# Two feed-forward stages: seven block products summed in PSUM, in one order for all chunks

**Trace summary.** How to read it: one execution, slowest core, us unless ns; L and a number is a source line. 1 busy time by engine, 2 the same in 40 slices (tenths; PEclk the granted TensorE clock), 3 DMA queues, 4 the chain that set the end, 5 groups by cost and what they waited for, 6 DMA issues and landing times.

```text
span 2851.9 us, 33571 instructions
## 1 busy us (share of the span) xinstructions
PE 2714.8 (95%) x13446; PEld 2219.5 (78%) x13446; DVE 1665.9 (58%) x1991; ACT 868.1 (30%) x1326; POOL 1629.9 (57%) x1268
## 2 busy tenths in 40 slices
PE   7999998989999999999999999999996999998998
PEld 6989885878888878788887777887765777776887
DVE  4365637498878732535213444557588999995121
ACT  5354426231111111222113334235453122222132
POOL 3631311779888877755332110474148898995874
PEclk9999999999999999999999999999998999999999
DMA  5432330512222364435533233342111222225432
GB/s 209 163 119 89 104 126 23 177 67 75 88 89 74 107 218 155 141 73 115 146 93 78 69 110 137 124 133 74 49 70 59 74 73 76 74 91 190 162 135 109
DMA packets 184531, 309.36 MB, mean 108 GB/s; under 512 B 6981, under 2 KB 117936, under 8 KB 184376
## 3 DMA queue, kind: packets, MB, share of 16 engines
q1 hardware_dynamic: 133504, 206.06, 23.2%
q10 hardware_dynamic: 50871, 101.16, 10.0%
HBM read 232.18 MB, written 75.01 MB: 108 GB/s over the span
## 4 chain that ended last, share of the span: by engine, by line
PE 77%; DVE 17%; ACT 3%; issue 2%; POOL 1%; DMA 0%; ACTq 0%; DVEq 0%; POOLq 0%
PE PS L991 20%; PE PS L291 20%; PE PS L1005 17%; PE PS L1616 4%; PE PS L2686 3%; PE PS L1622 3%; DVE SC L1234 2%; PE PS L1673 2%; DVE SC L1231 2%; PE PS L2320 2%; DVE SC L1256 1%; PE PS L2362 1%; PE PS L2390 1%; PE PS L2378 1%; DVE WLf L1197 1%
## 5 line engine op out<-in xcount | busy, mean ns | idle before, releaser
L3383 POOL CAST WH<-raw 128x512 fp32r<-128x512 f32 (+1 forms) x240 | 179.1, 761 | 926.2 <-issue 712.9
L291 PE MATMUL PS<-UH,WH 128*128 128x512 f32 x1040 | 425.2, 409 | 8.8 <-DVE UL L739 3.7
L291 PE MATMUL PS<-UH,WL 128*128 128x512 f32 x1040 | 406.5, 391 | 0.0
L291 PE MATMUL PS<-UL,WH 128*128 128x512 f32 x1040 | 405.9, 390 | 0.0
L3387 POOL TENSOR_TENSOR WL<-raw,WH 128x512 fp32r<-128x512 f32 (+1 forms) x240 | 336.3, 1411 | 0.0
L991 PE MATMUL PS<-UH,WH 128*128 128x512 f32 x640 | 255.9, 400 | 50.7 <-DVEq L1277 28.5
L1453 POOL TENSOR_TENSOR WL<-WLf,WH 128x1024 fp32r<-128x1024 f32 (+1 forms) x120 | 293.1, 2456 | 0.0
L1482 POOL TENSOR_TENSOR WL<-raw,WH 128x512 fp32r<-128x512 f32 x176 | 268.0, 1532 | 0.0
L991 PE MATMUL PS<-UL,WH 128*128 128x512 f32 x640 | 254.5, 398 | 0.0
L991 PE MATMUL PS<-UH,WL 128*128 128x512 f32 x640 | 253.7, 396 | 0.0
L291 PEld LDWEIGHTS PS<-UH,WH 128*128 128x128 f32 x1040 | 195.5, 188 | 70.6 <-issue 19.4
(11 more groups left out here) (410 smaller groups left out, 6352.6 us busy)
## 6 DMA issues: line engine op xcount, KB each, us to landing
raw<-in_w_down SPq DMA_DIRECT2D x44, 1024.0 KB, 5.7
raw<-in_w_up SPq DMA_DIRECT2D x33, 1024.0 KB, 5.2
raw<-in_w_in SPq DMA_DIRECT2D x27, 1024.0 KB, 10.6
act_rows<-SC SPq DMA_DIRECT2D x22, 1024.0 KB, 4.7
ULf<-act_rows SPq DMA_DIRECT2D x28, 512.0 KB, 3.6
XTf<-xres ACTq DMA_DIRECT2D x6, 2048.0 KB, 14.4
raw<-in_w_gate SPq DMA_DIRECT2D x11, 1024.0 KB, 5.3
raw<-in_w_out SPq DMA_DIRECT2D x8, 1024.0 KB, 6.1
```

What stands on the lines that cost most here:

```text
L291: mm = pe.matmul(PS[:, banks[f], :], w[:, k, f * P:(f + 1) * P], u[:, k, half(h)], start=(k == 0 and j == 0), stop=(k == n_k - 1 and j == 2))
L3383: pool.tensor_copy(wh[slot][:, cols], raw[slot % 2][:, cols]).then_inc(hi_done[slot], 1)
```

**Timings so far.**

- median of three runs: 2852.81 us
- profiled execution: its time, its span: 2853.69 us, 2851.9 us
- TensorE busy in the span: 2714.8 us (95%)
- VectorE, ScalarE, GpSimd busy: 1665.9, 868.1, 1629.9 us
- chain that ended last: TensorE, VectorE, ScalarE: 77%, 17%, 3%
- block products, first stage, 623.4 to 1006.9 us: TensorE, VectorE, GpSimd busy: 383.5, 314.2, 334.1 us
- second stage, 2228 to 2581 us (353 us): TensorE, VectorE, GpSimd busy: 335.7, 323.7, 307.5 us
- TensorE at L991 waiting for VectorE at L1277 (release of the first banks): 28.5 us in 2 waits, longest 21.0
- TensorE at L991 waiting for VectorE at L1219 and at L1280: 22.2 us in 9 waits; 4.5 us in 1
- TensorE at L1005 waiting with no releaser named: 19.0 us in 2 waits, longest 13.3

**Reference program.**

```python
# first block: convolution on the gate alone
v = rmsnorm(h, norm_ffn_w[l])
gate = causal_depthwise_conv(v @ w_gate[l], conv_w[l], conv_b[l])
h = h + (jax.nn.silu(gate) * (v @ w_up[l])) @ w_down[l]
...
# second block: convolution on both halves
z = h @ w_up                      # (1024 tokens) x (2 * 2816)
zc = conv_w[2] * z + conv_w[1] * shift_right(z, 1) + conv_w[0] * shift_right(z, 2) + conv_b
g, u = zc[..., :D_FF], zc[..., D_FF:]
return (jax.nn.gelu(g, approximate=True) * u) @ w_down
```

**Modification.** The seven products are another Strassen variant, in the order 1, 5, 6, 3, 7, 2, 4 for every chunk. Product 6 is added by TensorE onto product 1 in the same bank, 7 and 4 onto that, and 3 onto product 5; ScalarE takes a snapshot (512 columns) of the bank after products 1, 5 and 6, and VectorE adds a snapshot to each of three banks, in PSUM. Gate chunks use banks 0 to 3, up chunks banks 4 to 7, and ScalarE and VectorE read the finished pairs from PSUM for the convolution. The weight sums are four operations of 512 columns, and GpSimd splits seven pieces of 512 (the first chunk's high parts go to ScalarE). The order of the input sums at the start, of SyncE's loads, and of the first loads and splits for the down product are changed with it; the second stage's residual is loaded in four parts.

```diff
-            PRODUCTS = ({2: 0, 5: 1, 3: 2, 4: 3, 1: 4, 6: 5, 7: 6}, {2: 2, 5: 3, 3: 0, 4: 1, 1: 7, 6: 4, 7: 5})
+            UNITS = (1, 5, 6, 3, 7, 2, 4)
+            SUMS = (5, 6, 3, 7)
+            BLOCK = {1: 2, 6: 2, 7: 2, 4: 2, 5: 1, 3: 1, 2: 0}
...
+            def product_of(self, pe, c, p):
+                which, j = c % 2, self.UNITS.index(p)
+                pe.wait_ge(*self.w_low(self.unit(c, j)))
+                if p == 1:
+                    pe.wait_ge(*self.pair_read(which, c // 2, 1))
+                elif p in (2, 5):
+                    pe.wait_ge(*self.pair_read(which, c // 2, 0))
+                if c == 0 and p in (5, 6, 7, 4):
+                    pe.wait_ge(*self.x_low((5, 6, 7, 4).index(p) + 1))
+                if p == 6:
+                    pe.wait_ge(*self.snapped(c, 1))
+                elif p == 3:
+                    pe.wait_ge(*self.snapped(c, 5))
+                elif p == 7:
+                    pe.wait_ge(*self.snapped(c, 6))
+                elif p == 4:
+                    pe.wait_ge(*self.combined(c, 22))
+                H, L = self.operand(WH, c, j), self.operand(WL, c, j)
+                for k in range(4):
+                    uh, ul = self.product_input(p, k)
+                    for i, (w, u) in enumerate(((H, uh), (H, ul), (L, uh))):
+                        mm = pe.matmul(PS[:, 4 * which + self.BLOCK[p], :], w[:, k, :], u, start=(p in (1, 2, 5) and k == 0 and i == 0), stop=(k == 3 and i == 2), skip_group_check=True)
+                mm.then_inc(self.m_full.sem, 1)
...
             # ScalarE
-                def copy(c): ...
+                def snap(c, p):
+                    if c >= 1 and p == 1:
+                        act.wait_ge(*self.comb(3 * c))
+                    act.wait_ge(*self.product(c, p))
+                    act.activation(self.snapshot(c, p), PS[:, 4 * (c % 2) + self.BLOCK[p], :], ACT.Copy).then_inc(self.snap.sem, 1)
...
+                for j in (0, 5, 6):
+                    weight_high(j)
+                input_high(0, joined(aH), joined(aLf))
+                for j in (1, 2, 3, 4):
+                    weight_high(j)
+                input_high(1, XTr[:, 4:8, half(1)], XT[:, 0:4, half(0)])
+                for f in self.halves(0):
+                    gate_tap(0, f)
+                for f in self.halves(0):
+                    gate(0, f)
+                up_taps(0)
+                input_high(2, UH[:, 0:4, half(1)], XT[:, 0:4, half(1)])
+                input_high(3, UL[:, 0:4, half(1)], XT[:, 4:8, half(0)])
                 for g in range(1, FG):
-                    copy(2 * g - 2)
-                    gate_taps(g)
-                    copy(2 * g - 1)
-                    gates(g)
-                    if self.second:
-                        ups(g)
+                    c = 2 * g - 2
+                    for p in (1, 5, 6):
+                        snap(c, p)
+                    gate_tap(g, 0)
+                    gate_tap(g, 1)
+                    snap(c + 1, 1)
+                    gate(g, 0)
+                    snap(c + 1, 5)
+                    snap(c + 1, 6)
+                    gate(g, 1)
+                    if g < FG - 1:
+                        up_taps(g)
...
             # VectorE
+                    dve.tensor_tensor(s1, a21, a22, ALU.add).then_inc(self.w_sum.sem, 1)
+                    dve.tensor_tensor(s2, s1, a11, ALU.subtract).then_inc(self.w_sum.sem, 1)
+                    dve.tensor_tensor(s4, a12, s2, ALU.subtract).then_inc(self.w_sum.sem, 1)
+                    dve.tensor_tensor(s3, a11, a21, ALU.subtract).then_inc(self.w_sum.sem, 1)
...
+                def combine(c, what):
+                    if what == 11:
+                        dve.wait_ge(*self.snapped(c, 1))
+                        dve.wait_ge(*self.product(c, 2))
+                        dve.tensor_tensor(block(0), block(0), self.snapshot(c, 1), ALU.add).then_inc(self.comb.sem, 1)
+                    elif what == 12:
+                        dve.wait_ge(*self.snapped(c, 6))
+                        dve.wait_ge(*self.product(c, 3))
+                        dve.tensor_tensor(block(1), block(1), self.snapshot(c, 6), ALU.add).then_inc(self.comb.sem, 1)
+                    else:
+                        dve.wait_ge(*self.pair_read(c % 2, c // 2, 1))
+                        dve.wait_ge(*self.snapped(c, 5))
+                        dve.wait_ge(*self.product(c, 7))
+                        dve.tensor_tensor(block(3), block(2), self.snapshot(c, 5), ALU.add).then_inc(self.comb.sem, 1)
...
+                for g in range(2, FG):
+                    c, more = 2 * g - 2, g + 1 < FG
+                    ups(g - 1, c + 1)
+                    for what in (12, 22, 11):
+                        combine(c, what)
+                    gate(g, 0)
+                    if more:
+                        weight_sums(c + 2)
+                    gate(g, 1)
+                    combine(c + 1, 12)
+                    combine(c + 1, 22)
+                    if not more:
+                        ring_low(0)
+                    combine(c + 1, 11)
+                ring_low(1)
+                ups(FG - 1)
...
             # GpSimd, chunk c, piece j
+                        pool.wait_ge(*self.operand_free(c, j))
+                        pool.tensor_copy(self.operand(WH, c, j), self.operand_raw(c, j)).then_inc(self.w_hi.sem, 1)
...
+                        pool.tensor_tensor(self.operand(WL, c, j), self.operand_raw(c, j), self.operand(WH, c, j).bitcast(F32), ALU.subtract)\
+                            .then_inc(self.w_low.sem, 1)
```

More of the change, by code:

```diff
@@ L883, in setup @@
                 self.d_full, self.y_full, self.y_free = s("d_full", self.CHUNKS - 3), s("y_full", 2 * KT), s("y_free", 2 * KT)
-                self.res = [s(f"res{h}", 16) for h in range(2)]
+                self.res = [s(f"res{h}", 32) for h in range(2)]
+                self.order = tuple((c, p) for c in range(2 * self.GROUPS) for p in self.UNITS)
+                self.snaps = [(c, p) for c, p in self.order if p in (1, 5, 6)]
                 release(self.seg + "_head", 0, self.g_full, 2, 0)
@@ L886, in setup, with product @@
                 release(self.seg + "_head", 1, self.u_full, 2, 0)
-                self.CG, self.CU = sc(0, 2 * T), sc(4 * T, 2 * T)
+                self.up = [sc(0, T), sc(T, T)]
                 self.g = [sc(2 * T, T), sc(3 * T, T)]
[L890 to L903, removed]
+            def product(self, c, p):
+                return self.m_full(self.order.index((c, p)) + 1)
@@ new lines, in snapped, with snapshot, combined, tokens_of @@
+            def snapped(self, c, p):
+                return self.snap(self.snaps.index((c, p)) + 1)
+            def snapshot(self, c, p):
+                slot = {1: 0, 5: 1, 6: 2}[p]
+                return sc(4 * T + slot * HALF, HALF)
+            def combined(self, c, what):
+                return self.comb(3 * c + (12, 22, 11).index(what) + 1)
+            def tokens_of(self, c, f):
+                return pair(2 * (c % 2) + f)
+            def halves(self, g):
+                return (1, 0) if g == 0 else (0, 1)
@@ new lines, in at, with pair_read, pair_full @@
+            def at(self, g, f):
+                return 2 * g + self.halves(g).index(f)
+            def pair_read(self, which, g, f):
+                n = self.at(g, f) + 1
+                return self.c2(n) if which == 0 else self.u2(n) if self.second else self.prod(n)
+            def pair_full(self, act, which, g, f):
+                if g == 0:
+                    act.wait_ge(*(self.u_full if which else self.g_full)(f + 1))
+                elif f == 0:
+                    act.wait_ge(*self.combined(2 * g - 2 + which, 11))
+                    act.wait_ge(*self.combined(2 * g - 2 + which, 12))
+                else:
+                    act.wait_ge(*self.product(2 * g - 2 + which, 4))
+                    act.wait_ge(*self.combined(2 * g - 2 + which, 22))
@@ new lines, in unit_order, with unit, operand, operand_raw @@
+            def unit_order(self, c):
+                return (0, 5, 6, 1, 2, 3, 4) if c == 0 else tuple(range(7))
+            def unit(self, c, j):
+                return 7 * c + self.unit_order(c).index(j) + 1
+            def operand(self, t, c, j):
+                at = self.BASE[c % 2] + j * 4 * P
+                return t[:, at:at + 4 * P].rearrange("p (k n) -> p k n", k=4)
+            def operand_raw(self, c, j):
+                src = raw[c % 2][:].rearrange("p (k n) -> p k n", k=KT)
+                p = self.UNITS[j]
+                return src[:, 0:4, 0:P] if p == 1 else src[:, 4:8, 0:P] if p == 2 else src[:, 4:8, P:CH] if p == 4 else self.operand(WLf, c, j)
@@ L905, in product_input, with operand_free @@
+            def operand_free(self, c, j):
+                if c == 1:
+                    return self.g_full(2) if j < 4 else self.u_full(2)
+                return self.product(c - 2, self.UNITS[j])
             def product_input(self, p, k):
```

(159 more changed lines are left out.)

229 lines of the change are left out of this document (71 added, 158 removed).

**Estimate beforehand.** The prediction took TensorE to bound both stages' block products if operands come in time, with VectorE between matmuls in the second. Middle 30 + entries 10 + exits 15 = 55 us saved; predicted 2800 us, range 2778 to 2835.

**Effect.** Faster: a run takes 2.4% less time than it did.

The median fell from 2852.88 us (four runs, 2849.68 to 2853.73) to 2782.95 us (four runs, 2782.79 to 2783.71); the ratio is 0.9757, 95% interval 0.9741 to 0.9774. The time was 17 us under the predicted 2800 us and inside its range.

The account below looks back on a forecast made before the run.

Parts of the forecast that it names:

- the middle: Second stage's block products: a pair of chunks goes from 41.5 us to TensorE's 38.35 us, saving 30 us.
- The exits: Waits after the block products, 13.28 us and, in the first stage, 5.7 us: mostly go through earlier loads and splits, 15 us.
- the entries: TensorE's waits for the first block product of each stage: 7 us saved in the first, 3 us in the second.
- VectorE's work for a pair must be under 38.35 us: Second stage: VectorE has about 30 us of work for a pair, under 38.35, so TensorE sets the pace.
- the feared waits ahead of the fourth and fifth products: First-stage entry: starting some 14 us sooner gives part back where these products wait for inputs split later; 7 us stay saved.
- GpSimd as the way to the other side: GpSimd's seven 512-column casts and subtractions cost 23 us a chunk instead of 19.2, time about 2930 us; slower overall given 0.10.

**Why the prediction was right, and where it was off.**

**The main cause.** The kernel got 70 us faster because TensorE waits far less for VectorE, and loses less at a lower clock behind such waits: 31.0 us in the block products of the second stage, 17.3 us ahead of the first block product of the two stages (28.5 to 11.3), and 19.0 us ahead of the two down products (5.7 and 13.3 to none). That it is VectorE's work, and not the new banks or the new order, is shown for the middle by a run of the kernel before with three quarters of one convolution step left out and nothing else changed: its second stage's block products took 393.9 us instead of 422.9 (391.9 after the change). In the other direction, the changed kernel with the convolution reading SBUF and the old amount of combining work took 2813.7 us instead of 2783.0, with 416.3 us in those products; the 6.6 us up to 422.9 were not traced. The exits are shown in part and the entries only for the second stage, as told below.

**The middle of the second stage: right.** The prediction said that a pair of chunks, 41.5 us there, would run at TensorE's 38.35 us once VectorE had about 30 us of work for it, worth 30 us. After the change a pair took 38.1 us, VectorE had 25.8 us (180.7 us in seven pairs), and the products were 31.0 us shorter. The prediction took the whole 3.15 us of a pair for waiting; in the trace 20.7 us of the 31.0 are waiting (26.7 to 5.9 us), and 10.3 us are matmuls that ran faster (396.3 to 386.0 us busy, granted clock 0.96 to 0.99). Neither part of the relief carries the gain alone: with the convolution back to SBUF the products took 404.7 us, with the combining work put back 397.9 us, with both 416.3 us. The two parts cover for each other, so that their single effects (12.8 and 6.0 us) sum to less than the joint one (24.4 us).

**"VectorE's work for a pair must be under 38.35 us": right here, but not the true condition.** With 35.0 us a pair the kernel before, three quarters of one convolution step left out, ran at TensorE's pace, and with 35.1 us the changed kernel with both parts put back did not. The condition is a place in the list: the addition that frees the way for product 4, the last one of a chunk, must be done when TensorE comes to it. In the changed kernel it waits 0.96 us for its own product and is done 1.7 us early, 2.7 us of room in all. With the combining work alone put back it was still done 0.3 us early and TensorE did not wait; with both parts put back it was late, and TensorE waited 1.32 us in each pair.

**The entries: mis-sized, and for a wrong reason.** This is the step that failed. The prediction put the wait of 21.0 us ahead of the first block product in the first stage and that of 7.5 us in the second; the trace has them the other way round. So where it forecast 7 us saved in the first stage and 3 in the second, 10 in all, it was 7.5 and 9.7, 17.3 in all. In the first stage the convolution of the first gate half ended at 613.2 us, 2.4 us before TensorE was free, so that nothing was left to wait for, and the feared waits ahead of the fourth and fifth products came to 0.2 us. In the second stage they did come, 2.8 us for a snapshot ahead of the third product and 3.1 us ahead of the fifth, which needs an input split later (the trace names no releaser there); these are part of its 391.9 us. With two more subtractions (6.5 us) on VectorE ahead of the first convolution, the second stage's wait went from 11.3 to 15.8 us and the kernel to 2793.2 us, so VectorE's list does bound the entry of the second stage. What the new order, whose first product needs one gate half instead of two, gave by itself was not run apart.

**The exits: right, 15 us forecast, 19.0 measured.** Both waits went entirely. With the first two splits of the activations put back behind the last group's work, the down products waited again for 2.5 and 8.4 us (5.7 and 13.3 before), and the kernel took 2799.0 us. So the place of the splits is 10.9 of the 19.0 us; the other 8 us, the earlier loads among their possible causes, were not traced.

**Small terms not in the sum.** The first stage's products took 2.0 us less at a granted clock of 1.00 instead of 0.99 of full speed, the second stage's down product 2.0 us less, and the long stretch between the stages 0.7 us more. That stretch hides a gain and a loss: the first stage's down product took 241.9 us from its start to its end instead of 252.1, and right behind it stands a new wait of 9.7 us for GpSimd's split of the next weights.

**GpSimd as the way to the other side: rightly weighed.** The prediction said that seven casts and subtractions of 512 columns could cost 23 us a chunk and make about 2930 us, if each pair went on costing 1.554 + 1.749 us; by its own figures, 3.8 us more for each of some 38 chunks on top of the 55 us gained, that is nearer 2945 us. A pair of them took 2.1 to 2.4 us and a chunk 15.2 us, as the convolution no longer reads SBUF beside them. The risk was real: with the convolution reading SBUF again, GpSimd was busy without a pause at 19.4 us a chunk, and the kernel took 2799.7 us. The Trainium skill says in "SBUF — State Buffer", section "Who interferes with whom", that a VectorE instruction with two SBUF inputs contends with a GpSimd instruction that reads SBUF, while one with at most one SBUF input, outside the two-port modes, does not. The trace agrees: in the second stage the convolution step over 1,022 columns took 1.282 us on average after the change, with one input in PSUM, and 2.553 us before it, with both in SBUF.

**What to carry to other kernels.**

When an engine that isn't the bottleneck is behind a wait of the one that is, look for the place in its list where the two meet. The room is the idle time ahead of that instruction and the time between its end and the moment when its reader comes to it (here 0.96 + 1.7 us), not the busy share. Reading one operand of an elementwise step from PSUM instead of SBUF relieved two engines at once here, VectorE and GpSimd beside it (15.2 instead of 19.4 us a chunk). When waits are priced, compare the busy time of the waiting engine too: here a third of the gain in the middle was matmuls at a higher granted clock and not waiting. Before a wait is put into a sum, read its start time: a total over two stages says how much there is, not where.

**What the runs showed of the hardware.**

A VectorE scalar_tensor_tensor over 1,022 columns took 1.28 us with its first input in PSUM; with both in SBUF, beside a busy GpSimd, it took 2.55 us on average and up to 3.3 us in the second stage of the kernel before. Over 254 columns, both inputs in SBUF, it still took 1.78 us on average: a quarter of the columns in 70% of the time. GpSimd's cast of 512 columns took 0.6 us, or 1.07 or 1.6 us. Two casts of the kernel after: the first lies inside two VectorE multiplications with both inputs in SBUF (2343.53 to 2347.27 us), the second starts while VectorE waits.

```profile
2344.57 1.61 POOL L1544 CAST WH<-WLf 128x512 fp32r<-128x512 f32 x1
...
2348.36 0.61 POOL L1544 CAST WH<-raw 128x512 fp32r<-128x512 f32 x1
```

Behind a wait of 2.63 us TensorE took 10.13 us for 32 matmuls, at a granted clock of 0.70 on average over that stretch, and 12.0 us for the next 55, at 1.00.

TensorE can accumulate onto a bank while ScalarE's snapshot of it and VectorE's additions in PSUM stand between the products: 1,632 matmuls followed each other at 370.17 us/1632 = 0.227 us, no slower than with a bank of its own for each product (383.45 us/1680 = 0.228 us, at a granted clock of 0.99 instead of 1.00).
